# Recurrence, linear attention and memory branch: order of the table loads, the sigmoids and the scan

## The diff under test

- Recurrence: the forget gate's sigmoid goes first, the query's next, the output gate's last; the logarithm follows the gate's bounds directly, the scan follows the logarithm, and the products of q and of the output gate come after the scan.
- Linear attention: the sigmoids of the gates (`unopened`) of a head move to the end of the head before; q and k are scaled or copied ahead of the log-sigmoid; the copy from `f_` to `g` is dropped and the scan reads `f_`; VectorE takes the two side sums in other places.
- All heads of both: the table of exponential and logarithm is loaded explicitly ahead of the wait for `meaned`; one side product's eviction is split off behind the next head's gates.
- Memory branch: the first silu moves into the end of linear attention; the output gate's sigmoid moves behind the exponentials and the copy of v, with one more table load after it; the first three blocks of scores wait for the head before instead of for this head's exponentials.

```diff
@@ -2601,12 +2601,13 @@
         self.zeroed, self.masked = self.sem("zeroed"), self.sem("masked")
-        names = "activated gated logged summed decays folded scored kcopied updated states mixed squared meaned rooted stored"
+        self.oged, self.boxed = self.sem("oged"), self.sem("boxed")
+        names = "scored kcopied updated states mixed squared meaned rooted stored"
         if self.TOGETHER == 1:
-            self.steps = Steps(self.sem("steps"), names)
+            self.steps = Steps(self.sem("steps"), "activated lowered logged summed decays folded " + names)
             y.comes(self.steps.sem, 0, len(self.steps.names))
         else:
-            self.steps = HalfSteps(self.sem("steps"), names, "logged summed decays folded")
+            self.steps = HalfSteps(self.sem("steps"), "activated summed decays folded " + names, "activated summed decays folded")
             y.comes_at(self.steps.sem, lambda k: self.steps.at("stored", k))
@@ -2627,8 +2628,9 @@
         n = self.beside[h][1] - self.beside[h][0]
-        early = 2 if h + 1 < self.HEADS or n > 5 else 1
-        return early, early, 0, n - 2 * early
+        if h + 1 == self.HEADS:
+            return 1, 1, 1, n - 3
+        return 2, 2, 0, n - 4
 
@@ -2674,11 +2676,10 @@
 
-    def scalar(self, act, q, b):
+    def scalar(self, act, q, b, then=None):
         c, side, steps = self.c, self.side, self.steps
...
         by_tile = "p (t f) -> p t f"
-        act.wait_ge(self.zeroed, 1)
         for h in range(self.HEADS):
@@ -2687,17 +2688,17 @@
             self.activate(act, q, b, h)
-            if steps.stands("logged", h):
-                steps.wait(act, "gated", h)
-                steps.done(act.activation(g[:, :], f_[:, :], self.LOG), "logged")
+            if steps.stands("summed", h):
                 steps.wait(act, "summed", h)
...
                 steps.done(act.activation(eg[:, :], g[:, :], ACT.Exp, scale=self.RATE), "decays")
+            act.wait_ge(self.boxed, h + 1)
             share(0)
...
                 q(done)
+                act.wait_ge(self.zeroed, 1)
                 for half in range(2):
@@ -2708,11 +2709,17 @@
             share(2)
+            act.preload_act_table_set("natural_log_exp_and_others")
             steps.wait(act, "meaned", h)
...
             steps.done(act.activation(g[:, :], g[:, :], ACT.Exp, scale=-0.5), "rooted")
-            share(3)
+            side.scalar(act, self.shares(h)[3] - 1)
+            self.between(act, h, then)
+            side.scalar(act, 1)
+
+    def between(self, act, h, then):
+        pass
 
@@ -2725,15 +2732,9 @@
             share = lambda i: side.vector(dve, q, self.shares(h)[i])
-            side.vector(dve, q, self.lead())
-            steps.wait(dve, "activated", h)
-            leads, rows = steps.stands("logged", h), self.rows(h)
-            if leads:
-                self.prepare(dve, q, h)
-            steps.done(dve.tensor_tensor(og[:, :], og[:, :], box[3], ALU.mult), "gated")
-            if leads:
-                steps.wait(dve, "logged", h)
-                steps.done(dve.tensor_tensor_scan(g[:, :], c.tab("restart"), g[:, :], 0.0, ALU.mult, ALU.add), "summed")
+            rows = self.rows(h)
+            self.prepare(dve, q, h)
+            if steps.stands("folded", h):
                 steps.wait(dve, "decays", h)
@@ -2767,7 +2768,7 @@
 
-    LOG, RATE, TOGETHER = ACT.Copy, 1.0 / 16, 2
+    RATE, TOGETHER = 1.0 / 16, 2
 
@@ -2795,31 +2796,46 @@
 
-    def activate(self, act, q, b, h):
-        if h % 2 == 0:
-            act.wait_ge(self.risen, h // 2 + 1)
-            q(act.activation(self.pre[:, :], b[5][:, :], ACT.Identity, bias=self.c.col("gla_fb", h // 2)))
-        last = act.activation(self.og[:, :], self.box[3], ACT.Sigmoid)
-        if h % 2:
-            self.steps.done(last, "activated")
-        else:
-            q.free(last)
+    def open(self, act, h):
+
         for t in (2 * h, 2 * h + 1):
             act.activation(self.unopened[:, t, :], self.unopened[:, t, :], ACT.Sigmoid).then_inc(self.opened, 1)
-        act.preload_act_table_set("natural_log_exp_and_others")
+
+    def between(self, act, h, then):
+        if h + 1 < self.HEADS:
+            self.open(act, h + 1)
+        else:
+            then.activate(act, 0)
+
+    def activate(self, act, q, b, h):
+        pre, u = self.pre, self.u
+        act.activation(self.og[:, :], self.box[3], ACT.Sigmoid).then_inc(self.oged, 1)
         if h % 2 == 0:
-            self.steps.done(log_sigmoid_act(act, q, self.u[:, :], self.pre[:, :]), "activated")
+            act.preload_act_table_set("natural_log_exp_and_others")
+            act.wait_ge(self.risen, h // 2 + 1)
+            q(act.activation(pre[:, :], b[5][:, :], ACT.Identity, bias=self.c.col("gla_fb", h // 2)))
+            self.steps.done(log_sigmoid_act(act, q, u[:, :], pre[:, :]), "activated")
 
     def prepare(self, dve, q, h):
-        q(dve.scalar_tensor_tensor(self.f_[:, :], self.pre[:, :], 0.0, self.u[:, :], ALU.min, ALU.subtract))
-        self.side.here(dve, self.inputs[h][-1])
+        side, steps = self.side, self.steps
+        dve.wait_ge(self.oged, h + 1)
+        dve.tensor_tensor(self.og[:, :], self.og[:, :], self.box[3], ALU.mult).then_inc(self.boxed, 1)
+        if h % 2:
+            side.vector(dve, q, 2)
+            return
+        side.here(dve, self.inputs[h][-1])
         q(dve.tensor_scalar(self.q_[:, :], self.box[0], 0.125, None, ALU.mult))
         q(dve.tensor_copy(self.kinv[:, :], self.box[1]))
+        side.vector(dve, q, 1)
+        steps.wait(dve, "activated", h)
+        q(dve.scalar_tensor_tensor(self.f_[:, :], self.pre[:, :], 0.0, self.u[:, :], ALU.min, ALU.subtract))
+        steps.done(dve.tensor_tensor_scan(self.g[:, :], self.c.tab("restart"), self.f_[:, :], 0.0, ALU.mult, ALU.add), "summed")
+        side.vector(dve, q, 1)
 
...
 
-    HEADS, LOG, RATE = 8, ACT.Ln, 1.0
+    HEADS, RATE = 8, 1.0
 
@@ -2839,15 +2855,25 @@
     def activate(self, act, q, b, h):
-        q.free(act.activation(self.og[:, :], self.box[3], ACT.Sigmoid))
+        self.steps.done(act.activation(self.f_[:, :], self.box[1], ACT.Sigmoid), "activated")
         q.free(act.activation(self.q_[:, :], self.box[0], ACT.Sigmoid))
-        self.steps.done(act.activation(self.f_[:, :], self.box[1], ACT.Sigmoid), "activated")
+        act.activation(self.og[:, :], self.box[3], ACT.Sigmoid).then_inc(self.oged, 1)
         act.preload_act_table_set("natural_log_exp_and_others")
+        self.steps.wait(act, "lowered", h)
+        self.steps.done(act.activation(self.g[:, :], self.f_[:, :], ACT.Ln), "logged")
 
     def prepare(self, dve, q, h):
-        q(dve.tensor_scalar(self.f_[:, :], self.f_[:, :], self.olb[:, h:h + 1], self.lbc[:, h:h + 1], ALU.mult, ALU.add))
+        steps = self.steps
+        steps.wait(dve, "activated", h)
+        steps.done(dve.tensor_scalar(self.f_[:, :], self.f_[:, :], self.olb[:, h:h + 1], self.lbc[:, h:h + 1], ALU.mult, ALU.add),
+                   "lowered")
+        steps.wait(dve, "lowered", h)
         q(dve.tensor_scalar(self.kinv[:, :], self.f_[:, :], -1.0, 1.0, ALU.mult, ALU.add))
+        steps.wait(dve, "logged", h)
+        steps.done(dve.tensor_tensor_scan(self.g[:, :], self.c.tab("restart"), self.g[:, :], 0.0, ALU.mult, ALU.add), "summed")
+        dve.wait_ge(self.oged, h + 1)
         q(dve.tensor_tensor(self.q_[:, :], self.q_[:, :], self.box[0], ALU.mult))
+        dve.tensor_tensor(self.og[:, :], self.og[:, :], self.box[3], ALU.mult).then_inc(self.boxed, 1)
 
@@ -2864,7 +2890,7 @@
 
-    def tensor(self, pe, b):
+    def tensor(self, pe, b, before):
         c, side, steps, qk, v, e, lanes = self.c, self.side, self.steps, self.qk, self.v, self.e, self.lanes
@@ -2877,9 +2903,14 @@
             pe.wait_ge(self.activated, h // 2 + 1)
-            steps.wait(pe, "exps", h)
+            if h:
+                steps.wait(pe, "rooted", h - 1)
+            else:
+                before.steps.wait(pe, "stored", before.HEADS - 1)
             rows = slice(64 * (h % 2), 64 * (h % 2) + 64)
             for j in range(TT):
+                if j == TT - 1:
+                    steps.wait(pe, "exps", h)
                 last = pe.matmul(b[j][:, 0:S - j * P], qk[rows, 1, tile_cols(j)], qk[rows, 0, j * P:S], start=True, stop=True)
@@ -2907,13 +2938,7 @@
             if h == 0:
-                self.activate(act, h)
-            side.here(act, self.inputs[h][-1])
-            if h:
-                act.wait_ge(self.given, h)
-            else:
                 before.steps.wait(act, "stored", before.HEADS - 1)
-            q.free(act.activation(og[:, :], box[1], ACT.Sigmoid))
             act.preload_act_table_set("natural_log_exp_and_others")
@@ -2927,7 +2952,12 @@
             act.activation(v[:, :, :], b[4][:, :].rearrange("p (t f) -> p t f", t=TT), ACT.Copy).then_inc(self.v_ready, 1)
+            side.here(act, self.inputs[h][-1])
+            if h:
+                act.wait_ge(self.given, h)
```

(10 more changed lines are left out.)

## The computation

```python
def hgrn2_recurrence(q, f_logit, v, lb):
    ...
    f = lb + (1.0 - lb) * jax.nn.sigmoid(f_logit.astype(jnp.float32))
    k = 1.0 - f
    ...
    gc = jnp.cumsum(chunks(jnp.log(f)), axis=3)
    g_last = gc[:, :, :, -1:, :]
    q_dec = qc * jnp.exp(gc)
    k_inv = kc * jnp.exp(-gc)
    k_end = kc * jnp.exp(g_last - gc)
    ...
    scores = jnp.where(causal, jnp.einsum('bhntd,bhnsd->bhnts', q_dec, k_inv), 0.0)
    o_intra = jnp.einsum('bhnts,bhnse->bhnte', scores, vc)
    upd = jnp.einsum('bhnsd,bhnse->bhnde', k_end, vc)
    ...
    # in token_mixer: q = silu(q); o = rms_norm(o) * norm_g; y = o * silu(og)

def gla_mix(fb, f_up, f_bias, norm_g):
    ...
    log_alpha = hk(jax.nn.log_sigmoid(f_lo @ f_up + f_bias) / GLA_TAU)
    q = hk(q) * dk ** -0.5
    ...
        b = jnp.cumsum(la_c, axis=1)
        qd = q_c * jnp.exp(b)
        kd = k_c * jnp.exp(-b)
        att = jnp.where(mask, jnp.einsum('blhd,bshd->bhls', qd, kd), 0.0)
    ...
    o = head_rms_norm(from_chunks(o), norm_g)
    return o.reshape(bsz, t, GLA_DV) * jax.nn.silu(og)

def mlstm_mix(fc, conv_w, conv_b, i_bias, f_bias, norm_g):
    ...
    q, k = _split(jax.nn.silu(causal_dwconv(qk, conv_w, conv_b)), (MLSTM_DQK, MLSTM_DQK))
    ...
        d = jnp.exp(log_d - m_t[..., None])
        sc = jnp.einsum('blhd,bshd->bhls', q_c, k_c) * d
        ...
        h = num / jnp.swapaxes(jnp.maximum(jnp.abs(den), jnp.exp(-m_t)), 1, 2)[..., None]
    ...
    h = head_rms_norm(from_chunks(h), norm_g.reshape(MLSTM_HEADS, dv))
    return h.reshape(bsz, t, MLSTM_DV) * jax.nn.sigmoid(og)
```

## Where the time went without the edit

| | before |
|---|---|
| median of 3 runs (lowest to highest) | 3850.16 us (3848.69 to 3851.2) |
| the profiled execution: its time, its span | 3850.42 us, 3848.6 us |
| PE (TensorE) busy in the span | 3682.0 us, 96% |
| DVE (VectorE) busy | 1795.6 us, 47% |
| ACT (ScalarE) busy | 1326.5 us, 34% |
| POOL (GpSimd) busy | 1036.8 us, 27% |
| mean granted TensorE clock, share of full speed | 0.982 |

### Its profile

One profiled execution on the slowest core, in us unless ns is written; L12 is line 12 of the kernel. 1 busy time (PEld: TensorE's weight loads), 2 busy tenths in 40 slices (PEclk: granted clock), 3 DMA queues, 4 the chain that ended last, 5 costly groups with the idle time before them and its releaser, 6 DMA issues. The chain is left out here.

```text
span 3848.6 us, 48163 instructions
## 1 busy us (share of the span) xinstructions
PE 3682.0 (96%) x19804; PEld 2997.7 (78%) x19804; DVE 1795.6 (47%) x2768; ACT 1326.5 (34%) x2153; POOL 1036.8 (27%) x540
## 2 busy tenths in 40 slices
PE   8999999999999988988999999999999999999998
PEld 7887777887788867777777777888788888787886
DVE  4334664333643345664434545772333462334663
ACT  3222563323322233433333333333343332444332
POOL 0000225553000000003445544554444444331000
PEclk9999999999999999999999999999999999999999
DMA  4333112222233322011212222223322222211222
GB/s 149 98 96 92 44 39 72 80 82 73 74 104 99 98 62 91 30 38 51 65 63 73 83 88 95 97 96 98 103 88 88 97 95 99 66 56 50 99 99 82
DMA packets 90090, 312.50 MB, mean 81 GB/s; under 512 B 10384, under 2 KB 11152, under 8 KB 89616
## 3 DMA queue, kind: packets, MB, share of 16 engines
q1 hardware_dynamic: 89872, 309.43, 25.1%
HBM read 305.16 MB, written 4.19 MB: 80 GB/s over the span
## 5 line engine op out<-in xcount | busy, mean ns | idle before, releaser
L333 POOL TENSOR_TENSOR w_lo<-w_raw,w_hi 128x1024 fp32r<-128x1024 f32 (+1 forms) x353 | 853.8, 2419 | 568.2 <-ACT w_hi L327 546.9
L365 PE MATMUL s_acc<-xn_hi,w_hi 128*128 128x512 f32 x1824 | 717.3, 393 | 36.7 <-DVE xn_lo L1837 16.1
L365 PE MATMUL s_acc<-xn_lo,w_hi 128*128 128x512 f32 x1824 | 712.9, 391 | 0.0
L365 PE MATMUL s_acc<-xn_hi,w_lo 128*128 128x512 f32 x1824 | 712.4, 391 | 0.0
L327 ACT ACTIVATE w_hi<-w_raw 128x1024 fp32r<-128x1024 f32 (+2 forms) x421 | 434.5, 1033 | 599.8 <-PE s_acc L365 500.5
L352 POOL CAST w_hi<-w_raw 128x1024 fp32r<-128x1024 f32 (+1 forms) x167 | 177.7, 1064 | 1475.2 <-DVE w_lo L333 781.9
L333 DVE TENSOR_TENSOR w_lo<-w_raw,w_hi 128x1024 fp32r<-128x1024 f32 (+1 forms) x235 | 283.3, 1206 | 366.3 <-ACT w_hi L327 365.5
L365 PEld LDWEIGHTS s_acc<-xn_hi,w_hi 128*128 128x128 f32 x1824 | 344.3, 189 | 113.6 <-DVE xn_lo L1837 17.7
L365 PEld LDWEIGHTS s_acc<-xn_lo,w_hi 128*128 128x128 f32 x1824 | 344.6, 189 | 72.1 <-issue 1.2
L365 PEld LDWEIGHTS s_acc<-xn_hi,w_lo 128*128 128x128 f32 x1824 | 344.3, 189 | 72.1
L365 PE MATMUL s_acc<-hidden_hi,w_hi 128*128 128x512 f32 x784 | 305.0, 389 | 0.0
(11 more groups left out here) (642 smaller groups left out, 6151.4 us busy)
## 6 DMA issues: line engine op xcount, KB each, us to landing
w_raw<-in_f_up SPq DMA_DIRECT2D x132, 512.0 KB, 3.7
w_raw<-in_mg_w SPq DMA_DIRECT2D x64, 512.0 KB, 3.6
w_raw<-in_g_up SPq DMA_DIRECT2D x64, 512.0 KB, 3.5
w_raw<-in_f_down SPq DMA_DIRECT2D x48, 512.0 KB, 3.6
w_raw<-in_hg_w SPq DMA_DIRECT2D x32, 512.0 KB, 3.8
w_raw<-in_g_down SPq DMA_DIRECT2D x32, 512.0 KB, 3.5
w_raw<-in_fox_w SPq DMA_DIRECT2D x24, 512.0 KB, 3.6
w_raw<-in_f_down SPq DMA_DIRECT2D x24, 384.0 KB, 3.1
```

The source lines that it names most:

```text
L333: eng.tensor_tensor(lo, raw, value, ALU.subtract).then_inc(self.parted, 1)
L365: last = pe.matmul(out, w[:, slot, tile_cols(k)], v[:, k0 + k, :], start=start and k == 0 and n == 0, stop=stop and k == kt - 1 and n == 2)
```

## Measured

The edit saved 1.2% of the run time.

The kernel takes 3803.78 us (median of 4 runs, 3802.89 to 3806.71), against 3850.68 us for the kernel before beside it: a ratio of 0.9877, with a 95% interval of 0.9862 to 0.9893. That is 46.9 us less. The profiled execution took 3802.89 us with a span of 3801.1 us; the mean granted clock went from 0.982 to 0.987.

The account below looks back on a forecast made before the run. TensorE was taken to bound these stages, so only waits and clock could change: 20.5 us of waits plus 5 us of clock, given as 25 us, from 3850 to 3825 us, range 3804 to 3842 us.

Parts of the forecast that it names:

- The three waits that were priced: TensorE's waits: linear attention's folded keys 9.0 us, memory branch's exponentials 8 of 8.7, recurrence's folded keys 3.5 of 4.2.
- the logarithm's earlier place: Recurrence: the logarithm no longer waits for three VectorE products, taking 3.5 of 4.2 us off the folded keys' waits.
- the strongest way to end slower: Added table loads, 12 ahead of `meaned` and 4 in the memory branch, delay ScalarE's evictions; TensorE waits for banks: 3860 us.
- a quarter, 5 us: Two stretches of 165 and 185 us, clocks 0.92 and 0.96: 5 us regained of some 20 us of full-speed time lost.
- that it follows the waits: Assumption behind the 5 us clock gain: TensorE's low granted clock follows its waits.
- The 2.50 us for the scaling of q: Linear attention: this scaling leaves the chain ahead of the folded keys, part of 4.9 us removed against a 4.5 us wait.

Follow-up runs that it names:

- linear attention's two chains: Changed kernel with six VectorE copies ahead of the folded keys and the inline table loads put back, in linear attention's heads 0 and 2: 3827.17 us.

## Looking back

### Why the prediction was right in direction and too small

The change was forecast to take 25 us, from 3850 to 3825 us; it took 46.9 us, to 3803.8 us, just under the stated range of 3804 to 3842 us. The main cause of the gain is that most of TensorE's waits in linear attention, the memory branch and the recurrence are gone, and with them the stretches of matmuls at about half speed that came after. In the two traces the three stages lost 29.1 us of idle time and 21.6 us of slow matmuls, 50.7 us in all.

- Bound: TensorE was said to bound these stages, with the same matmuls in both kernels, so that only waits and the clock could move. This is right; only these two terms moved.
- The three waits that were priced (linear attention's folded keys, the memory branch's exponentials, the recurrence's folded keys) were to lose 20.5 us of 21.9. They lost 7.8, 8.7 and 1.8 us, 18.3 us. The sum is nearly right, but not for the recurrence: there the logarithm's earlier place was to take 3.5 of 4.2 us, and no run shows that it shortens this wait. Where the recurrence's first microseconds had a granted clock of 1.00, the wait was 4.2 us in the old order and 4.8 us in the new one; where they had 0.66, it was 2.9 and 2.4 us.
- The waits that were not priced: TensorE also waited 5.2 and 3.1 us for ScalarE to empty banks in the recurrence, and 3.0 us for the even heads' results in linear attention. All three are gone in the trace after, 11.3 us. The change was read as a cure for three waits, though the same chains end in these as well; in the trace before they stood in the list of waits. The 5.2 us came back with the recurrence's old order alone, so they are the change's. The 3.1 us did not; that wait goes with the clock at the recurrence's beginning as well.
- The table loads ahead of `meaned` were counted only as 12 added loads, the strongest way to end slower; six loads that ScalarE made inline went in exchange. In linear attention's even heads the explicit load replaced two of these, one for the logarithm and one for the exponential, 1.28 us each, on the path to the next head's scores. With these put back in the changed kernel, linear attention took 168.1 us instead of 160.2. The Trainium skill (ScalarE: Activation LUTs, "Rules for kernel authors") says that the set `natural_log_exp_and_others` serves both functions with one load; the trace agrees, with two loads before and one after.
- The clock: the step "with most of these gone I take back a quarter, 5 us" failed, by far the largest miss. The matmuls got back 21.6 us in the two traces, 18.4 of them in linear attention and the memory branch, the two stages whose clocks of 0.92 and 0.96 were read as some 20 us lost. With the memory branch alone as before, 8.7 us of waits came back and the stage grew by 16.0 us. With six idle VectorE copies ahead of linear attention's folded keys, and nothing in its old order, the wait grew by 6.7 us and the stage by 11.6. So 7.3 and 4.8 of the 18.4 us hung on waits that were forecast to go, and 4.2 us came back with the inline table loads, which were not priced. The quarter was given no reason; taking the whole 20 us would have given a gain of about 40 us. At the lower clock 128x512 matmuls start 0.43 us apart, as behind a wait of 2.06 us in the run with the inline loads, and otherwise 0.23 us apart. The Trainium skill (TensorE: Matmul & The Clock Gate, "What's actually happening") says that the array runs at one of two clocks, 1.2 or 2.4 GHz; the trace agrees, with one distance about twice the other.
- What the low clock follows: that it follows the waits, as was assumed, is right for the sum of a stage and not for each wait. With two idle copies instead of six the waits grew by 0.9 us and the stage by 2.6 us, and the 1.6 us of slow matmuls came after another wait, of 0.69 us, which the changed kernel passes at full clock.
- The 2.50 us for the scaling of q was a wrong price with little effect. In the trace after, the same instruction takes 0.42 us, and the product with q later in the chain takes 2.50 us, each time while GpSimd splits weights. VectorE's rows after, then GpSimd's row beside the long one (start, duration):

```profile
1758.34 0.42 DVE L2827 TENSOR_SCALAR gla_q<-inbox_a 128x512 f32<-128x512 f32 x1
...
1765.88 2.50 DVE L2739 TENSOR_TENSOR gla_qd<-gla_q,gla_eg 128x512 f32<-128x512 f32 x1 [0.78 <-ACT gla_eg L2694]
```

```profile
1765.43 2.40 POOL L333 TENSOR_TENSOR w_lo<-w_raw,w_hi 128x1024 fp32r<-128x1024 f32 x1
```

  So moving it ahead did not take 2.50 us off the chain: from the gate's eviction to the folded keys head 0 took 18.0 us before and 14.3 us after, and a wait of 0.8 us was left. The Trainium skill (SBUF — State Buffer, "SBUF: two separate sides") says that VectorE, with two SBUF inputs or in a two-port mode, and GpSimd take a shared port pair whole, one blocking the other; the trace agrees, since 0.69 us became 2.50 where a GpSimd split of 2.40 us ran beside it.

By runs, the parts are: the recurrence put back alone cost 6.8 us, the memory branch 17.9 us, and linear attention's two chains 23.4 us. These add up to 48.1 us, against the 46.9 us measured for the whole; as the 4 runs of each spread over 4 to 9 us, so close an agreement is partly luck. By the lengths of the stages alone they are 6.8, 16.0 and 18.9 us, 41.7 of the 50.7 us.

Open: 3.6 of the 22.5 us of linear attention. Of the 13.2 us by which the recurrence's traces differ, 6.4 us go with the clock at its beginning, 1.00 in the trace before and 0.66 in the trace after, and not with its order. With the same new code it took 345.9 us from 0.66 and 351.0 us from 1.00. Why it began differently is open, since the change touches no stage ahead of it.

### What to carry to other kernels

Where TensorE is busy 96% of the span and the granted clock of a stretch is below 1.00, price the waits of a stage at more than their length: here it was 1.7 to 2.1 times in sum (16.0 us for 8.7 us in the memory branch, 11.6 for 6.7 with the six copies, 7.9 for 3.8 with the inline loads). Do not price a single wait so: with two copies, 0.9 us more of waiting cost 2.6 us, as the slow matmuls came behind a later wait. List every wait in the stretch, not only those that the change names, since one late engine shows up as several: a chain's own wait, and a bank that it empties late. When a change adds an explicit table load, look first for the inline loads that it replaces.

### What the runs showed of the hardware

A wait does not always make the clock fall, and a short one can. Behind 2.06 us of idle time for a bank the matmuls started 0.43 us apart, while behind the 2.0 us that the changed kernel still waits in the recurrence the granted clock of the stretch from 900 to 910 us is 1.00. Behind one and the same wait of 0.69 us in linear attention the matmuls ran at full speed in the changed kernel and at half of it when VectorE's copies had delayed an earlier step.

Nor does the length of the wait decide at the beginning of the recurrence. TensorE waits 2.15 us just ahead of the recurrence in both kernels; its first matmul there, in the kernel before and in the changed one:

```profile
578.32 0.47 PE L365 MATMUL hg_b<-xn_hi,w_hi 128*128 128x512 f32 x1 [2.15 <-PEq L498]
```

```profile
579.61 0.47 PE L365 MATMUL hg_b<-xn_hi,w_hi 128*128 128x512 f32 x1 [2.15 <-PEq L498]
```

From 580 to 585 us the granted clock was then 1.00 in the kernel before and 0.66 in the changed one. A slow beginning can hide a later wait. Before, TensorE reached its next waits early, and waited 3.08 us for a bank and then 1.73 us for the first folded keys. After, it waited for neither. With the recurrence's old order and the rest of the changed kernel it also began at 0.66, and waited only 0.43 us, for the keys. What sets the clock at that point was not tried.
